# Diagonal matrices of a depthwise convolution made four at a time by VectorE, with its taps shared anew

**Profiler page.** The page is one execution under the profiler, slowest core; times in us unless marked ns, Lnnn a source line. Parts: engine busy times, 40 slices in busy tenths (PEclk is TensorE's granted clock), DMA queues, the critical chain, the costliest instruction groups (busy, mean ns, idle before and its releaser), DMA issues.

```text
span 1499.7 us, 20979 instructions
## 1 busy us (share of the span) xinstructions
PE 1454.5 (97%) x7748; PEld 1249.1 (83%) x7749; DVE 1180.2 (79%) x948; ACT 979.7 (65%) x814; POOL 103.8 (7%) x125
## 2 busy tenths in 40 slices
PE   7999999999899999999999999999999999999997
PEld 7998999989777788788788878878878887887886
DVE  4776555437955898898899789889889978988986
ACT  5543444435883776777777677677777767767774
POOL 0411000003850000000000000000000000000000
PEclk9999999999899999999999999999999999999999
DMA  8634565563403799999899999999999999999993
GB/s 289 230 113 155 183 190 175 197 196 128 141 15 127 273 360 361 339 352 374 326 355 361 349 340 356 358 351 350 364 340 349 364 354 337 356 372 335 352 361 115
DMA packets 202976, 425.32 MB, mean 284 GB/s; under 512 B 7682, under 2 KB 52866, under 8 KB 202930
## 3 DMA queue, kind: packets, MB, share of 16 engines
q1 hardware_dynamic: 202066, 421.56, 79.3%
q0 software_dynamic: 864, 3.15, 0.6%
HBM read 423.63 MB, written 1.05 MB: 283 GB/s over the span
## 4 chain that ended last, share of the span: by engine, by line
PE 87%; ACT 4%; DVE 3%; issue 2%; POOL 2%; DMA 1%; SPq 0%; ACTq 0%; POOLq 0%; DVEq 0%
PE ps L1201 27%; PE ps L1203 26%; PE ps L1202 26%; PE ps L1432 2%; PE ps L1499 2%; DVE w_lo L322 2%; POOL work L505 2%; ACT w_hi L317 1%; ACT diag L666 1%; DMA raw<-in_ev_w_in 1%; PE ps L1259 1%; PE ps L1275 1%; ACT xs L645 1%; ACT xT_hi L712 1%; PE ps L1446 0%
## 5 line engine op out<-in xcount | busy, mean ns | idle before, releaser
L322 DVE TENSOR_TENSOR w_lo<-raw,w_hi 128x2048 fp32r<-128x2048 f32 x399 | 910.2, 2294 | 183.1 <-ACT w_hi L317 182.5
L317 ACT ACTIVATE w_hi<-raw 128x2048 fp32r<-128x2048 f32 x399 | 763.5, 1917 | 232.2 <-PE ps L1203 220.6
L1201 PE MATMUL ps<-w_hi,xT_hi 128*128 128x512 f32 (+1 forms) x960 | 373.7, 389 | 10.1 <-DVE w_lo L322 9.4
L1203 PE MATMUL ps<-w_hi,xT_lo 128*128 128x512 f32 (+1 forms) x960 | 367.8, 383 | 0.0
L1202 PE MATMUL ps<-w_lo,xT_hi 128*128 128x512 f32 (+1 forms) x960 | 367.1, 382 | 0.0
L1201 PE MATMUL ps<-w_hi,act_hi 128*128 128x512 f32 x600 | 235.9, 393 | 3.0 <-DVE act_lo L1024 1.8
L1202 PE MATMUL ps<-w_lo,act_hi 128*128 128x512 f32 x600 | 233.6, 389 | 0.0
L1203 PE MATMUL ps<-w_hi,act_lo 128*128 128x512 f32 x600 | 233.6, 389 | 0.0
L1201 PEld LDWEIGHTS ps<-w_hi,xT_hi 128*128 128x128 f32 x960 | 180.5, 188 | 46.8 <-DVE w_lo L322 12.7
L1203 PEld LDWEIGHTS ps<-w_hi,xT_lo 128*128 128x128 f32 x960 | 180.4, 188 | 36.1
L1202 PEld LDWEIGHTS ps<-w_lo,xT_hi 128*128 128x128 f32 x960 | 180.7, 188 | 33.4
(11 more groups left out here) (206 smaller groups left out, 948.9 us busy)
## 6 DMA issues: line engine op xcount, KB each, us to landing
raw<-in_od_moe_w SPq DMA_DIRECT2D x336, 1024.0 KB, 6.9
raw<-in_ev_ffn_w SPq DMA_DIRECT2D x33, 1024.0 KB, 5.2
raw<-in_ev_w_in SPq DMA_DIRECT2D x14, 1024.0 KB, 9.7
raw<-in_od_w_pw SPq DMA_DIRECT2D x12, 1024.0 KB, 5.2
raw<-in_ev_w_out SPq DMA_DIRECT2D x4, 1024.0 KB, 4.7
h<-in_x SPq DMA_DIRECT2D x2, 512.0 KB, 4.3
out<-xs SPq DMA_DIRECT2D x4, 256.0 KB, 2.0
row<-in_ev_norm_mix POOLq DMA_DIRECT2D x1, 512.0 KB, 6.7
```

The source lines that it names most:

```text
L317: act.activation(hi_unit(k), raw[:, k % RAW, :], ACT.Copy).then_inc(hi_done, 1)
L322: dve.tensor_tensor(lo_unit(k), raw[:, k % RAW, :], hi_unit(k).bitcast(F32), ALU.subtract).then_inc(lo_done, 1)
L1201: pe.matmul(into, a_hi, b_hi, start=start, stop=False)
L1203: return pe.matmul(into, a_lo, b_hi, start=False, stop=stop)
```

**Starting point.**

- runs of the kernel before: 1499.54, 1500.93, 1501.54 us; median 1500.93
- the profiled execution: 1501.52 us, span 1499.70 us
- busy, share of the span: PE 97%, DVE 79%, ACT 65%, POOL 7%
- the convolution's stage: first tap on TensorE to the last statistics: 399.72 to 436.60 us
- GpSimd's adds: 67, from 360.67 to 432.75 us

**Computes.**

```python
def conformer_conv(h, w_pw1, b_pw1, w_dw, b_dw, ln_g, ln_b, w_pw2, b_pw2):
    u = jax.nn.glu(h @ w_pw1 + b_pw1, axis=-1)
    u = causal_depthwise_conv(u, w_dw) + b_dw       # 31 taps, each channel by itself
    u = jax.nn.silu(layernorm(u, ln_g, ln_b))
    return u @ w_pw2 + b_pw2
```

**Patch.** VectorE takes over the diagonal matrices: `make_group` multiplies the identity, repeated four times, by four weights per channel, each repeated along 128 columns, one instruction for four matrices (19 groups, two of them with three). Two buffers hold a group each. The taps are shared anew: VectorE 89 taps (before 111), GpSimd and ScalarE 85 (71), TensorE 74 (66). After the loop, VectorE makes a group behind every two or three taps. ScalarE copies each even tile's sum between its products. TensorE turns tiles 0 to 3 ahead of its last two groups, and VectorE takes their statistics ahead of its last two sums. The last unit's split of the first loop (`tick`) goes behind the last gate on both engines.

```diff
-OWN_TAPS = [CONF_K] * 4 + [29, 8, 20, 1]
+OWN_TAPS = [CONF_K] * 4 + [20, 19, 7, 4]
 SHARED = [c for c in range(KD) if OWN_TAPS[c] < CONF_K]
-PE_TAPS = [(c, tap) for c in SHARED for tap in range(OWN_TAPS[c], CONF_K)]
-DIAGS = 8
+GROUP = 4
+DIAG_GROUPS = [(c, tap, min(GROUP, CONF_K - tap)) for c in SHARED for tap in range(OWN_TAPS[c], CONF_K, GROUP)]
...
-DVE_ORDER = tap_order(0, [0, 18, 33, 44])
-MADE_ORDER = tap_order(1, [0, 15, 29, 30])
+DVE_ORDER = tap_order(0, [0, 18, 44, 48])
+MADE_ORDER = tap_order(1, [0, 15, 40, 46])
...
-        diag = sb("diag", [P, DIAGS, P])
+        diag = sb("diag", [P, 2, GROUP, P])
...
-            for n, (c, tap) in enumerate(PE_TAPS):
-                if n >= DIAGS:
-                    act.wait_ge(diag_used, n - DIAGS + 1)
-                act.activation(diag[:, n % DIAGS, :], ident, ACT.Copy,
-                               scale=vecT[:, c, V_DW + tap:V_DW + tap + 1]).then_inc(diag_ready, 1)
-                if n >= DIAGS and n % 2:
-                    make_products(1)
-            make_products(len(MADE_ORDER) - made[0])
-            for c in range(0, KD, 2):
+            def copy_sum(c):
+
                 if c in SHARED:
-                    act.wait_ge(diag_used, taps_until(c + 1))
+                    act.wait_ge(diag_used, groups_until(c + 1 if c == 4 else c))
                 else:
                     act.wait_ge(conv_step, step_of(DVE_ORDER, c))
                 act.activation(dwc[:, c, :], shared_sum(c) if c in SHARED else conv_sum(c),
                                ACT.Copy).then_inc(conv_copied, 1)
+
+            for c, n in ((0, 4), (2, 4), (4, 8), (6, 13)):
+                make_products(n)
+                copy_sum(c)
+            make_products(len(MADE_ORDER) - made[0])
...
+            def make_group(g):
+
+                c, tap, n = DIAG_GROUPS[g]
+                if g >= 2:
+                    dve.wait_ge(diag_used, g - 1)
+                dve.tensor_tensor(diag[:, g % 2, 0:n, :], ident.unsqueeze(1).to_broadcast([P, n, P]),
+                                  vecT[:, c, V_DW + tap:V_DW + tap + n].unsqueeze(2).to_broadcast([P, n, P]),
+                                  ALU.mult).then_inc(diag_ready, 1)
...
+            at = 18 * (N_PW1 // 2 - 1)
+            for g in range(3, len(DIAG_GROUPS)):
+                if g == 5:
+                    tick(U_PW2 - 1)
+                left, groups = len(DVE_ORDER) - at, len(DIAG_GROUPS) - g
+                n = -(-left // groups)
+                conv_taps(at, n)
+                at += n
+                make_group(g)
+            add_shared(4)
+            add_shared(6)
+            stats(0)
+            add_shared(5)
+            add_shared(7)
+            ins = stats(1)
...
+            for g, (c, tap, n) in enumerate(DIAG_GROUPS):
+                if tap == OWN_TAPS[c]:
+                    pe.wait_ge(glu_done, c + 1)
+                pe.wait_ge(diag_ready, g + 1)
+                for i in range(n):
+                    ins = pe.matmul(shared_sum(c), diag[:, g % 2, i, :], glu[:, c, tap + i:tap + i + T],
+                                    start=tap + i == OWN_TAPS[c], stop=tap + i == CONF_K - 1)
+                ins.then_inc(diag_used, 1)
+                if g == len(DIAG_GROUPS) - 3:
+                    turn_conv(0)
+            turn_conv(1)
             spin(9, 0)
```

More of the change, by code:

```diff
@@ L344, in shared_sum, with groups_until @@
         def shared_sum(c):
[L346 removed]
+            return ps[:, (3, 3, 4, 7)[c - SHARED[0]], T * (c % 2):T * (c % 2 + 1)]
         def step_of(order, c):
             return order.index((c, OWN_TAPS[c] - 1)) + 1
[L352 to L354 removed]
+        def groups_until(c):
+            return [g[0] for g in DIAG_GROUPS].index(c) + [g[0] for g in DIAG_GROUPS].count(c)
         block = ctx.enter_context(nc.Block())
@@ L649, in _ @@
             for j in range(N_PW1 // 2):
+                last = j == N_PW1 // 2 - 1
                 tick(U_PW1 + 2 * j)
                 if j:
-                    make_products(7)
-                tick(U_PW1 + 2 * j + 1)
+                    make_products(4 if last else 7)
+                if not last:
+                    tick(U_PW1 + 2 * j + 1)
                 act.wait_ge(unit_done, U_PW1 + 2 * j + 2)
@@ L969, in _, with conv_taps @@
             tick(U_PW1 - 1)
-            def conv_taps(start, n=None):
-                for c, tap in DVE_ORDER[start:None if n is None else start + n]:
+            def conv_taps(start, n):
+                for c, tap in DVE_ORDER[start:start + n]:
                     wt = vecT[:, c, V_DW + tap:V_DW + tap + 1]
@@ L995, in _, with add_shared, stats @@
                 dve.wait_ge(glu_done, 2 * (j + 1))
-                conv_taps(18 * j, 9)
-            conv_taps(18 * j + 9)
-            for c in SHARED:
-                dve.wait_ge(conv_copied, c // 2 + 1)
+                if j < N_PW1 // 2 - 1:
+                    conv_taps(18 * j, 9)
+            def add_shared(c):
                 if c % 2:
+                    dve.wait_ge(diag_used, groups_until(c))
                     dve.wait_ge(prod_made, MADE_ORDER.index((c, 0)) + 1)
-                    if OWN_TAPS[c] > 1:
-                        dve.wait_ge(pool_step, step_of(POOL_ORDER, c))
+                    dve.wait_ge(pool_step, step_of(POOL_ORDER, c))
                 else:
+                    dve.wait_ge(conv_copied, c // 2 + 1)
                     dve.wait_ge(conv_step, step_of(DVE_ORDER, c))
                 dve.tensor_tensor(dwc[:, c, :], dwc[:, c, :], shared_sum(c) if c % 2 else conv_sum(c),
-                                  ALU.add).then_inc(conv_step, 1)
-            for half in range(2):
+                                  ALU.add).then_inc(shared_added, 1)
+            def stats(half):
                 for t in range(TT):
@@ L1369, in _, with turn_conv @@
                 by_channel(U_PW1 + 2 * j + 1, 5 + 2 * (j % 2))
-            for n, (c, tap) in enumerate(PE_TAPS):
-                first = tap == OWN_TAPS[c]
-                if first:
-                    pe.wait_ge(glu_done, c + 1)
-                pe.wait_ge(diag_ready, n + 1)
-                pe.matmul(shared_sum(c), diag[:, n % DIAGS, :], glu[:, c, tap:tap + T],
-                          start=first, stop=tap == CONF_K - 1).then_inc(diag_used, 1)
-            for half in range(2):
+            def turn_conv(half):
                 if half == 0:
-                    pe.wait_ge(pool_step, step_of(POOL_ORDER, 3))
-                    pe.wait_ge(conv_copied, 2)
+                    pe.wait_ge(pool_step, max(step_of(POOL_ORDER, 1), step_of(POOL_ORDER, 3)))
+                    pe.wait_ge(conv_copied, 4)
                 else:
-                    pe.wait_ge(conv_step, len(DVE_ORDER) + len(SHARED))
+                    pe.wait_ge(shared_added, len(SHARED))
                 for t in range(TT):
```

15 lines of the change are left out of this document (13 added, 2 removed).

**Estimate beforehand.** ScalarE's matrices and products set the pace before, GpSimd's adds after: 394.8 + 39.5 + 6.3 + 1.9 + 1.9 = 444.4; turned rows 12.8 late, 1501.52 + 12.8 = 1514.3, median 1513.7 us, range 1504.5 to 1517.

**After the run.** The kernel now needs 1.0% more time.

The changed kernel takes 1516.42 us in the median (1514.83 to 1517.0), the kernel before beside it 1500.28: a ratio of 1.0105, 95% interval 1.0088 to 1.0123. It is slower, as forecast, and 2.7 us above the forecast of 1513.7. The profiled execution took 1515.98 us with a span of 1513.82, so it stands 14.46 us above the profiled one of before.

A forecast was written before the change was run, and what follows sets the result against it.

The forecast's parts named there:

- GpSimd becomes the bound: Depthwise convolution's taps: GpSimd's 81 adds end last, at 444.4 against 432.75 before, covering ScalarE, VectorE and TensorE.
- Pitch, 39.5 us: GpSimd's 51 remaining adds: 30 alternating between tiles at 0.697 us and 21 following their own tile at 0.886.
- The split's 1.9: GpSimd's adds: the last VectorE split, moved among the taps, holds them for 1.9 us.
- The hold, 6.3 (4.8 to 8.4): GpSimd's adds: VectorE's 19 matrix groups, with two SBUF operands, each hold them 0.25 to 0.44 us, 6.3 in all.
- The rival without holds: Groups don't hold GpSimd, their operands being small and repeated: 3.8 to 6 us slower, 1505 to 1507; chance 0.11.
- The copy's wait, 1.9 (0 to 3): ScalarE's copy of tile 2's sum waits for VectorE's 66th tap, leaving GpSimd without products: 1.9 us.
- The tail, 2.7 and 0.8 for slow turns: After GpSimd's last add: sums, eight turns and statistics take 2.7 us, plus 0.8 for turns at the low clock.
- The early turn earns 1.15 us: Tail: statistics end 2.7 us after the last add, before 3.85, a gain of 1.15.
- TensorE's clock falls in the wait: TensorE idles from 436.4 to 445.2, so turns and fillers run slow; second turns start 12.8 us late, taken from 10.7 to 13.3.
- Nothing behind takes it up: After the turned rows: splits, second projection and experts wait in line, so the 12.8 us reaches the kernel's end.
- The other rivals: TensorE sets the stage's end, about 1497, chance 0.05; or stays at the low clock through the taps, near 1526, chance 0.03.

The follow-up runs named there:

- run 4: The changed kernel with seven taps of tile 5 moved from ScalarE and GpSimd to TensorE, in two more groups on VectorE: 1511.10 us.
- run 1: The changed kernel with the identity copied once into PSUM, so that matrix groups read one operand from there: 1506.55 us.
- run 9: The changed kernel with the old tap shares (VectorE 111, GpSimd 67, TensorE 66) and the identity read from PSUM: 1506.95 us.
- run 2: The changed kernel with ScalarE's copy of tile 2's sum eight products later: 1513.55 us.
- run 7: The changed kernel with the turn of tiles 0 to 3 and their statistics put back behind the last sums: 1512.57 us.
- run 10: The changed kernel with the identity in PSUM and the early turn of tiles 0 to 3 undone: 1507.27 us.
- run 3: The changed kernel with 18 filler matmuls between TensorE's last tap and the turns of tiles 4 to 7: 1514.65 us.
- runs 5: The kernel before with the new tap shares and start numbers alone, ScalarE still making all 74 matrices, nothing turned early: 1514.71 us.

**Why the prediction was right, and where not.**

- **GpSimd becomes the bound**: shown. Its last add ended at 443.74 (forecast 444.4), the sums behind it waited for it, and seven adds fewer gave 0.69 us each (run 4). VectorE's last group ended at 434.18 (434) and TensorE's last tap at 436.44 (436), both covered, as forecast.
- **Pitch, 39.5 us**: without the hold the 51 adds took 42.92 (run 1). In its rows the split lengthens one add by 2.06 (2.79 for 0.73) and the copy's wait takes 2.1, which leaves some 38.8 for the pitch, 0.7 less than forecast. The split's 1.9 was not tried by itself.
- **The hold, 6.3 (4.8 to 8.4)**: 6.24 by run 1, 0.33 for each of the 19 groups. That it came so near the value taken between the bounds is partly luck. The step from the split of 2048 columns down to a group of 512 held, though no row of before had such an operand. The Trainium skill (SBUF — State Buffer, "SBUF: two separate sides") says that a VectorE instruction with two SBUF inputs and a GpSimd instruction that reads SBUF exclude each other: whichever starts first holds the shared ports for its whole length. The runs agree: an add lasts 1.18 us beside a group that reads two SBUF operands, and adds have a mean of 0.731 where one operand lies in PSUM (run 9). The rival without holds falls, and it is almost what run 1 made by force: 1506.55, where it gave 1505 to 1507.
- **The copy's wait, 1.9 (0 to 3)**: the mechanism as forecast, with GpSimd out of work at 411.72 (near 412) and at work again at 413.82 (414.8). GpSimd stood for 2.09 us, so the term was right; but its removal gave back only 1.05 (run 2), as the adds then met more groups: the terms of the sum were not independent.
- **The tail, 2.7 and 0.8 for slow turns**: 3.64 measured for 3.5. Inside it a step failed: "The early turn earns 1.15 us". At the low clock it earned nothing (run 7), at the full clock 0.35 (run 10), since the statistics of the first half fit beside the last turns. The sum of the tail's instructions was near all the same: 2.7, where it took 2.93 at the full clock (run 1). Of the 0.92 by which runs 1 and 3 shorten the tail (2.93 for 3.85), the larger part is, by the rows' lengths, the two sums that went ahead.
- **TensorE's clock falls in the wait**: shown, at 0.50 from 440.15 and back at 450.39 (forecast 450.2), with fillers from 446.44 to 452.44 (447.0 to 452.7). ScalarE reads the turned rows 12.42 us later than before (453.58 against 441.16), for which 12.8 was taken. Its price to this point, 2.1, measured 2.35 (run 3).
- **"Nothing behind takes it up"**: this is the step that failed. Nothing gave time back, but the sum ended at the turned rows, and the clock fell once more inside the second projection, which took 23.24 us for 21.60. The missed term of 1.64 is the size of the difference between the forecast for the profiled execution, 1514.3, and the 1515.98 that it took; of the smaller ones, 0.4 too much up to the turned rows and 0.4 behind the projection and outside the span happen to cancel. The last 1.0 us of the 2.7 is that the median of the changed kernel lies 0.4 above its profiled execution, where the forecast set it 0.6 below.
- **The other rivals**: TensorE didn't set the end, and the low clock didn't last through the taps: the early stretch at 0.50 was even shorter than before, 3.41 us from 395.78 against the 10.3 in the earlier trace rows.

Why did relieving ScalarE of 19 us of matrices bring nothing? The time went into waits: ScalarE's products waited 9.5 us for GpSimd and its copies 9.7 for VectorE. The old shares were already such that ScalarE and GpSimd, on the odd tiles, ended together; the new ones gave GpSimd 14 adds more, and moving the matrices to VectorE made its adds dearer where they met a group. Of the 11.2 us by which the adds took longer, run 1 puts 6.2 on the hold and leaves 5.0 to the rest, the shares and the copy's wait among it.

**What to carry to other kernels.**

Before work is moved to VectorE, look at what GpSimd does beside it and where the operands lie: with two SBUF operands 19 short instructions cost another engine 6.2 us, and one operand in PSUM gave that back. When an engine is relieved, work out the next one's whole queue, with its pitch where every operation needs the last, before shares are moved to it, and check what a step that was moved forward, such as the early turn, then waits for. Follow a delay of TensorE through its breaks to the next long run of matmuls: what its clock loses there is a term of the sum, and a few fillers in a gap of 1.84 us were worth more than the early turn was meant to earn.

**What was not expected of the hardware.**

The break of 1.84 us between the turned rows and the second projection is the same in all kernels without fillers in it, and in 6 of their 12 profiles the projection took 23.2 us, with the granted clock at 0.50 for 3.4 us near its start; in the other six it took 21.6. In the two with fillers in the break it took 21.6. The kernel before belongs to the six without. What decides it the runs don't say; it isn't the fall in the tail, as run 3 had the one without the other, and runs 5 and 7 the reverse.
